# Feed-forward weights in a packed host layout, one transfer for each double block

### Which function is being tuned?

```python
  h = RMSNorm(x)*(1+scale1)+shift1
  [q|k|v|u] = h @ w_in
  ...
  x = x + gate1 * (concat(A, B) @ w_out)
  h = RMSNorm(x)*(1+scale2)+shift2
  x = x + gate2 * ( silu(dwconv3(h@w_up)_gate) * dwconv3(h@w_up)_val ) @ w_down
```

### Which lines change?

The host writes `w_up` as [11, 128, 8, 512] and `w_down` as [11, 128, 2048], so that what one partition gets of a double block lies in one piece: 16 KB of f32 for `w_up` (it was 16 pieces of 1 KB in two transfers) and 8 KB for `w_down` (it was 4 KB in each of two). One transfer loads a double block of either, issued at the same places as before; the down matmuls wait for a pair of blocks at once. `wdn2[m]` is the memory of `wdn_u[2m]` and `wdn_u[2m+1]`. Every engine computes what it did.

```diff
-    wup_d = din("w_up", [D, 2 * FF])
+    wup_d = din("w_up", [11, 128, 8, 512])
-    wdn_d = din("w_down", [FF, D])
+    wdn_d = din("w_down", [11, 128, 2 * D])
...
+        wdn2 = [abf(97 + 4 * m, [2048]) for m in range(11)]
...
                         if grp == 0:
-                            pe.wait_ge(l_wup[j // 2], 32 * (part + 1))
+                            pe.wait_ge(l_wup[j // 2], 16 * (part + 1))
...
+                        if ev == 0:
+                            pe.wait_ge(l_wdn[qq], 16 * (part + 1))
                         for j in (2 * qq, 2 * qq + 1):
-                            if ev == 0:
-                                pe.wait_ge(l_wdn[j], 16 * (part + 1))
...
             def load_up(m):
-                pool.dma_start(out=wup2[m][:, :, 0:256],
-                               in_=wup_v[:, :, m * 256:(m + 1) * 256]).then_inc(l_wup[m], 16)
-                pool.dma_start(out=wup2[m][:, :, 256:512],
-                               in_=wup_v[:, :, FF + m * 256:FF + (m + 1) * 256]).then_inc(l_wup[m], 16)
+                pool.dma_start(out=wup2[m], in_=wup_d[m]).then_inc(l_wup[m], 16)
...
-                def load_down(j):
-                    pool.dma_start(out=wdn_u[j], in_=wdn_v[:, j, :]).then_inc(l_wdn[j], 16)
+                def load_down(m):
+                    pool.dma_start(out=wdn2[m], in_=wdn_d[m]).then_inc(l_wdn[m], 16)
...
                     elif k < 13:
-                        load_down(2 * k - 4)
-                        load_down(2 * k - 3)
+                        load_down(k - 2)
...
+    wupL = np.ascontiguousarray(A(w_up)[0].reshape(8, 128, 2, 11, 256).transpose(3, 1, 0, 2, 4)).reshape(11, 128, 8, 512)
+    wdnL = np.ascontiguousarray(A(w_down)[0].reshape(11, 2, 128, D).transpose(0, 2, 1, 3)).reshape(11, 128, 2 * D)
```

More of the change, by code:

```diff
@@ L415, in build_nc @@
     wout_v = wout_d.rearrange("(kc p) e -> p kc e", p=128)
-    wup_v = wup_d.rearrange("(kc p) e -> p kc e", p=128)
-    wdn_v = wdn_d.rearrange("(j p) e -> p j e", p=128)
     wpool_v = wpool_d.rearrange("g c d -> c g d")
@@ L587, in build_nc @@
         l_wup = [sem("l_wup%d" % m) for m in range(11)]
-        l_wdn = [sem("l_wdn%d" % j) for j in range(NJ)]
+        l_wdn = [sem("l_wdn%d" % m) for m in range(11)]
         a_sq2 = sem("a_sq2")
@@ L1589 @@
         ng=ngv, w_in=A(w_in)[0], qkg=np.ascontiguousarray(qkg), rpbH=rpbH,
-        w_pool=A(w_pool)[0], pscale=pscale, w_out=A(w_out)[0], w_up=A(w_up)[0],
-        convw=convw, convb=convb, w_down=A(w_down)[0], ident=st['ident'], bones=st['bones'], i2=st['i2'])
+        w_pool=A(w_pool)[0], pscale=pscale, w_out=A(w_out)[0], w_up=wupL,
+        convw=convw, convb=convb, w_down=wdnL, ident=st['ident'], bones=st['bones'], i2=st['i2'])
     tables = {}
```

### Where does the old version spend its time?

One profiled execution on the slowest core, in us unless ns is written; L12 is line 12 of the kernel. 1 busy time (PEld: TensorE's weight loads), 2 busy tenths in 40 slices (PEclk: granted clock), 3 DMA queues, 4 the chain that ended last, 5 costly groups with the idle time before them and its releaser, 6 DMA issues.

```text
span 1919.4 us, 37795 instructions; the slowest of 8 cores (1903.2 to 1919.4 us)
## 1 busy us (share of the span) xinstructions
PE 1623.6 (85%) x11452; PEld 1048.8 (55%) x11452; DVE 1178.9 (61%) x2548; ACT 974.2 (51%) x2058; POOL 645.4 (34%) x678
## 2 busy tenths in 40 slices
PE   2429988878689999999975898886858999999997
PEld 1115554433457777777742455543436777777774
DVE  0015786745467777777743578764547777777774
ACT  0016777655444444444424678765545445444442
POOL 3245210215343333333335321021635333333333
PEclk9659999969799999999986999996979999999999
DMA  9992333499991011011174223349999101101001
GB/s 125 148 210 79 100 97 97 115 222 250 212 156 46 23 45 45 23 45 41 34 159 144 73 100 108 97 115 210 238 225 165 45 23 45 45 23 45 34 35 44
DMA packets 100189, 196.16 MB, mean 102 GB/s; under 512 B 8838, under 2 KB 54022, under 8 KB 99736
## 3 DMA queue, kind: packets, MB, share of 16 engines
q0 software_dynamic: 64672, 60.04, 23.3%
q1 hardware_dynamic: 35320, 133.71, 21.2%
HBM read 220.18 MB, written 33.57 MB: 132 GB/s over the span
## 4 chain that ended last, share of the span: by engine, by line
PE 58%; DMA 16%; DVE 8%; issue 8%; ACT 5%; POOL 3%; DVEq 0%; ACTq 0%; SPq 0%; POOLq 0%
PE ps L899 26%; PE ps L915 14%; DMA x<-s_arena 7%; PE ps L689 5%; PE ps L673 4%; DMA s_arena<-w_ada 4%; DMA s_arena<-w_down 3%; DVE s_arena L1341 2%; PE ps L760 2%; ACT s_arena L985 2%; PE ps L744 1%; DVE ps L1208 1%; DVE s_arena L1321 1%; ACT s_arena L1089 1%; DMA s_arena<-xs 1%
## 5 line engine op out<-in xcount | busy, mean ns | idle before, releaser
L899 PE MATMUL ps<-s_arena 128*128 128x258 bf16 x5632 | 680.4, 274 | 10.2 <-SPq L617 8.6
L899 PEld LDWEIGHTS ps<-s_arena 128*128 128x128 bf16 x5632 | 548.3, 98 | 158.2 <-issue 16.4
L1437 POOL TENSOR_TENSOR s_arena<-s_arena 128x256 bf16<-128x256 f32 x352 | 256.8, 730 | 605.7 <-ACT s_arena L1101 557.9
L1321 DVE SCALAR_TENSOR_TENSOR s_arena<-ps,s_convw,s_arena 128x256 f32<-128x256 f32 x704 | 337.0, 479 | 195.4 <-ACT s_arena L1089 192.6
L1089 ACT ACTIVATE s_arena<-ps,s_convb,s_convw 128x256 f32<-128x256 f32 x352 | 198.4, 564 | 479.6 <-PE ps L899 479.5
L915 PE MATMUL ps<-s_arena 128*128 128x512 bf16 x1408 | 369.9, 383 | 25.1 <-DMA s_arena<-w_down 11.7
L1324 DVE SCALAR_TENSOR_TENSOR s_arena<-ps,s_convw,s_arena 128x256 f32<-128x256 f32 x704 | 340.5, 484 | 75.6 <-DVE s_arena L1321 2.8
L915 PEld LDWEIGHTS ps<-s_arena 128*128 128x128 bf16 x1408 | 134.3, 98 | 143.5 <-issue 55.9
L1093 ACT ACTIVATE s_arena<-ps,s_convb,s_convw 128x256 f32<-128x256 f32 x352 | 195.7, 556 | 4.5 <-POOL s_arena L1437 4.4
L1376 POOL TENSOR_SCALAR s_arena<-s_arena,s_stat 128x1024 bf16<-128x1024 f32 x37 | 105.1, 2842 | 210.7 <-ACT s_stat L950 210.7
L985 ACT ACTIVATE s_arena<-ps 128x360 bf16<-128x360 f32 (+3 forms) x256 | 132.2, 527 | 83.4 <-DVE ps L1208 45.2
(11 more groups left out here) (91 smaller groups left out, 1583.6 us busy)
## 6 DMA issues: line engine op xcount, KB each, us to landing
s_arena<-rpbT SPq DMA_DIRECT2D x64, 640.0 KB, 4.9
s_arena<-w_up POOLq DMA_DIRECT2D x44, 512.0 KB, 45.7
s_arena<-xs SPq DMA_DIRECT2D x37, 512.0 KB, 4.8
s_arena<-xp SPq DMA_DIRECT2D x32, 512.0 KB, 8.7
x<-s_arena SPq DMA_DIRECT2D x32, 512.0 KB, 10.6
s_arena<-x SPq DMA_DIRECT2D x32, 512.0 KB, 3.3
s_arena<-w_ada POOLq DMA_DIRECT2D x48, 256.0 KB, 12.9
s_arena<-w_down POOLq DMA_DIRECT2D x44, 256.0 KB, 25.3
```

Source lines behind the costliest of these rows:

```text
L899: ins = pe.matmul(bank(2 * st_ + which)[:, 0:258], lhsT=wup2[j // 2][:, kc, which * 256 + j % 2 * 128: which * 256 + j % 2 * 128 + 128], r ...
L1321: dve.scalar_tensor_tensor(out=buf, in0=bank(2 * st_ + w)[:, 0:256], scalar=cw[:, ch, 0:1], in1=buf, op0=ALU.mult, op1=ALU.add).then_inc(d ...
L1437: pool.tensor_tensor(out=G[:, k % GSLOTS, :], in0=cv[st_], in1=sg[st_], op=ALU.mult).then_inc(g_G, 1)
```

### How long did it take before?

| | before |
|---|---|
| time, median of 3 runs | 1925.34 us (1921.07 to 1925.84) |
| the profiled execution: time, span of its slowest core | 1920.72 us, 1919.4 us |
| PE, DVE, ACT, POOL busy | 1623.6, 1178.9, 974.2, 645.4 us |
| GpSimd's queue (q0): packets, written | 64672, 60.04 MB |
| SyncE's queue (q1): packets, written | 35320, 133.71 MB |
| chain that ended last: PE, DMA | 58%, 16% |
| of it x<-s_arena, s_arena<-w_down | 7%, 3% |

### What was predicted before the run?

The prediction took the DMA engines to bound the kernel where the change acts. It saved 4 us at the output projection's end and 6 us at w_down, 10 a part, 20 in two: 1925 less 20 is 1905 us, range 1880 to 1930.

### What happened to the run time?

The kernel now needs 1.2% more time.

The kernel became slower: 1946.80 us median against 1924.54 us of the kernel before, and 1.0115 times its time with a 95% interval of 1.0095 to 1.0135.

A forecast was written before the change was run, and what follows sets the result against it.

The forecast's parts named there:

- the DMA engines bound the kernel where the change acts: Output projection and feed-forward start: the DMA engines set the pace, at a share of 1.08 to 1.17.
- w_up's pieces would be read at 350 GB/s and not 294: w_up loads: at w_down's rate, 23 MB in a part take 66 us of the engines and not 78, 12 us less.
- two thirds of the down matmuls' stall would go: Feed-forward: about two thirds of the wait for w_down goes, with the slow PE behind it, 6 us in a part.
- the end of the output projection would win 4 us in each part: End of the output projection: the last x store falls from 8.01 us to about 4, saving 4 us in a part.
- The backlog: w_up transfers still queued at the output projection's end and in front of w_down; the forecast had them gone.
- the last x store: End of the output projection: the store the feed-forward starts behind, forecast to fall from 8.01 us to about 4.
- the sum: For a part, 4 us in the output projection's end and 6 us at w_down, so 10; two parts 20 us.
- the 45.7 us that half a block took to land: w_up loads: a landing time of 45.7 us, read as putting w_up's queued transfers in front of w_down.
- an engine serving its two queues by turns: Rival: x stores wait behind 16 KB pieces, 1.5 us more in some 14 steps, less 8 us; about 1938 us; slower: 0.12.

### Why was the prediction wrong?

The forecast was 1905 us, faster; measured were 1946.80 us, slower, outside its range.

The main cause: w_up came in pieces of 16 KB for each partition where it had come in 1 KB, and so took the DMA engines from the bias tables and the x tiles, which were needed sooner. At the end of attention the queue that loads the tables moved 77 GB/s where it had moved 155, and in the output projection, where it moves x, 125 where it had moved 180 (part 0, means of the 8 cores). With all of the change but w_up in 1 KB pieces and two transfers again, the kernel took 1924.98 us, 1.0045 of before; the same packed memory was read. With one transfer for a block but pieces of 4 KB it was 1920.40 us, 1.0042 of before, so one transfer in place of two isn't it either; the awaited queue moved 155 and 176 GB/s in these stretches with 1 KB pieces, 143 and 147 with 4 KB. With all of w_up in 16 KB pieces VectorE waited 28.0 to 39.9 us for tables over the cores, with all of it in 1 or 4 KB pieces at most 3.6.

Point by point:

- That the DMA engines bound the kernel where the change acts: right. It is why the change could hurt.
- That w_up's pieces would be read at 350 GB/s and not 294, 12 us less of the engines in a part: nearly right, by a rate borrowed from w_down. In stretches of 6 us that hold w_up traffic alone, the mean over the cores and both parts went from 144 GB/s written to 165, so from 287 read to 330, 15%; single stretches lay from 104 to 188 before and from 143 to 182 after. For w_up's 23 MB in a part that makes 80 and 70 us, 10 less. In the rows below it is a tenth. The first two are of core 3 before, the others of core 4 after (length, busy us of each engine, PE clock, DMA share, GB/s):

```profile
521.00:527.00 6.00, 5.88 (x52) 4.57 (x50) 5.38 (x13) 4.11 (x9) 5.97 (x10) 1.00 1.25 146
527.00:533.00 6.00, 5.89 (x51) 4.56 (x50) 5.38 (x13) 4.42 (x11) 5.97 (x11) 1.00 1.22 139
```

```profile
534.00:540.00 6.00, 5.89 (x51) 4.46 (x48) 5.38 (x14) 3.97 (x9) 3.80 (x6) 1.00 1.01 161
540.00:546.00 6.00, 5.89 (x50) 4.46 (x48) 5.38 (x14) 3.97 (x9) 3.80 (x6) 1.00 1.02 156
```

- That two thirds of the down matmuls' stall would go, 6 us in each part: the stall fell from 13.3 to 7.5 us in both parts together (mean of the cores), by 44%, and the feed-forward stretches by 5.9 and 1.2 us, 7.1 where the forecast had 12.
- That the end of the output projection would win 4 us in each part: this step failed. The stage grew by 6.0 and 6.7 us. The backlog was gone at its end, as forecast, with a DMA share of 0.62 where it had been 1.14, and the last x store landed in 2.7 us (core 4, part 0), less than the 4 forecast; but the stage had lost more in its middle, where x transfers of 17 and 18 us stood in the chain of waits and the compute engines ran dry.
- What wasn't in the sum: the end of attention, where four w_up blocks are asked for while the last tables are loaded. The forecast put nothing there. It lost 9.2 us in each part, the largest term. The prediction read the 45.7 us that half a block took to land as a cost. It was the sign that small pieces gave way to the queue whose transfers were awaited.
- The way to a slower end that the prediction named, an engine serving its two queues by turns so that x stores stand behind 16 KB pieces, gave 1938 us and a chance of 0.12. It was the right mechanism, with the tables left out, and its nearness to 1946.80 is in part luck: it put 21 us on the x stores, where the output projections grew by 12.7, and nothing on the end of attention, which grew by 18.4. It deserved a larger chance, as the engines were known to be full and the chain to run through the other queue.

Both groups of blocks carry the loss. With the first four of the eleven double blocks of w_up, those asked for at the end of attention, alone in 1 KB pieces the stretches up to the output projections came back to 405.8 and 294.8 us, but the output projections took 107.1 and 104.4 and the kernel 1933.36 us, 1.0098 of before. With the later ones alone in 1 KB pieces, these stretches stayed long (417.7 and 303.0), the output projections took 87.7 and 92.5 and the kernel 1931.57 us, 1.0086 of before. With the first four blocks of 16 KB pieces moved behind the barrier at the end of attention the tables came in time and the kernel took 1957.79 us, 1.0226 of before: what is taken from the awaited queue moves with the blocks.

By the Trainium skill, "DMA: Bandwidth & Descriptors", section "Queues, rings and completion order", each engine goes round between the queues it has work for and switches at packet boundaries, a packet being some 9 to 17 descriptors. The trace agrees in that for each table of 8 pieces one block of 8 pieces passed, at 8.4 us a table. There it doesn't tell turns of a piece from turns of such a packet, as 8 pieces of either fit into one. With 4 KB pieces a block has 32 of them on an engine and an x tile 8, and in the output projection the queues passed 1.2 to 1: that is nearer to turns of one piece. With 1 KB pieces it was 2.9 to 1, so a strict piece each isn't shown either.

Still open: whether w_down's bigger pieces cost anything. With w_down packed alone the kernel took 1922.63 us, 1.0030 of before with an interval from 1.0002 to 1.0059, and its trace, of a run of 1932.1 us, is too far from the median to place so small a difference.

### What carries over to other kernels?

Where the DMA engines are full, as here, bigger pieces of a transfer that runs ahead are not simply cheaper: they give that queue a larger share, at the cost of the transfers that somebody waits for. Before making a prefetch quicker, list what else is in flight from its issue to its landing, and whose waits end on it; a prefetch that takes long to land but is waited for by nobody is well placed. Its piece size worked here as a priority, and most of the loss went where it was no larger than the pieces of the awaited queue: with 4 KB pieces against tables of 5 KB and x tiles of 4 KB no core waited over 2.7 us for tables. That was no gain either, as the kernel took 1.0042 of its time before.

### What was not expected of the hardware?

- The gain of rate from 1 KB to 16 KB pieces (read side, cast to half on the way) was only 15%: 287 GB/s became 330, means over the cores. With 4 KB pieces in one transfer it was 318, so most of it comes without the 16 KB. w_down showed none that stands out: 161 to 166 GB/s written in 4 KB pieces and 163 to 172 in 8 KB, in the stretches below, of before and of after (length, busy us of each engine, PE clock, DMA share, GB/s).

```profile
551.00:557.00 6.00, 6.00 (x49) 4.55 (x48) 3.81 (x9) 2.81 (x7) 1.45 (x2) 1.00 1.08 166
557.00:563.00 6.00, 5.59 (x43) 3.86 (x42) 4.39 (x10) 2.65 (x6) 2.00 (x3) 1.00 1.09 161
```

```profile
558.00:564.00 6.00, 5.25 (x39) 3.75 (x40) 3.49 (x8) 2.55 (x6) 1.46 (x2) 1.00 1.02 163
564.00:570.00 6.00, 5.00 (x37) 3.40 (x37) 3.88 (x9) 2.65 (x6) 1.45 (x2) 1.00 1.02 172
```

- A median hides such a loss. The x stores' median from issue to landing fell from 10.6 to 6.9 us with the change, and the maximum rose from 13.1 us to 24.0 (core 3 before, core 4 after). The chain goes through the long ones.
- The Trainium skill's rule in "DMA: Bandwidth & Descriptors", section "Bandwidth", is to batch transfers to 1 MiB or more, for rate. Here each w_up transfer went from 512 KB written to 1 MB and its rate rose by 15%, so the trace agrees for the transfer by itself; the kernel around it became 1.15% slower.
